# Gated delta rule: two heads in one 128x128 tile at every level of the triangular inverse, the odd head's chunk reversed

**Trace summary.** The page is one execution under the profiler, slowest core; times in us unless marked ns, Lnnn a source line. Parts: engine busy times, 40 slices in busy tenths (PEclk is TensorE's granted clock), DMA queues, the critical chain, the costliest instruction groups (busy, mean ns, idle before and its releaser), DMA issues.

```text
span 464.0 us, 6257 instructions; the slowest of 8 cores (457.3 to 464.0 us)
## 1 busy us (share of the span) xinstructions
PE 418.9 (90%) x2120; PEld 308.4 (66%) x2120; DVE 358.2 (77%) x744; ACT 229.3 (49%) x447; POOL 83.7 (18%) x74
## 2 busy tenths in 40 slices
PE   4879998799999999899998899999988989897892
PEld 1656886599888998788886788954545544454440
DVE  3964899973576647979869677554699999999995
ACT  3613634321433326645475255522468667676771
POOL 3330024165014240255402141000000000000000
PEclk9788999999999999999999799999999999999997
DMA  7992413321270306684669636659999999999500
GB/s 227 306 337 74 102 56 90 85 50 47 75 200 0 92 2 181 188 238 120 179 187 257 180 105 183 177 145 310 345 299 325 332 292 291 300 275 310 184 0 23
DMA packets 12954, 83.16 MB, mean 179 GB/s; under 512 B 1526, under 2 KB 1654, under 8 KB 3450
## 3 DMA queue, kind: packets, MB, share of 16 engines
q1 hardware_dynamic: 12922, 82.76, 59.2%
HBM read 82.49 MB, written 0.26 MB: 178 GB/s over the span
## 4 chain that ended last, share of the span: by engine, by line
PE 56%; DVE 38%; issue 2%; ACT 1%; DMA 1%; POOL 1%; DVEq 0%; SPq 0%; ACTq 0%
DVE w_l L1251 11%; DVE w_l L1258 10%; PE acc L481 5%; PE acc L427 4%; PE gb L631 4%; PE gb L613 4%; PE acc L457 4%; PE acc L429 4%; PE acc L428 4%; PE acc L458 4%; PE acc L459 4%; PE gb L628 3%; DVE ytap L1652 2%; PE gb L857 2%; PE fb L668 1%
## 5 line engine op out<-in xcount | busy, mean ns | idle before, releaser
L875 ACT CAST w_h<-ring 128x512 fp32r<-128x512 f32 x276 | 157.3, 617 | 109.8 <-PE acc L459 51.0
L1251 DVE TENSOR_TENSOR w_l<-ring,w_h 128x512 fp32r<-128x512 f32 x138 | 101.0, 732 | 27.5 <-ACT w_h L875 27.0
L1258 DVE TENSOR_TENSOR w_l<-ring,w_h 128x512 fp32r<-128x512 f32 x138 | 101.3, 734 | 13.9 <-ACT w_h L875 13.7
L1209 POOL TENSOR_TENSOR olev<-lt,cst 128x512 f32<-128x512 f32 x24 | 40.9, 1711 | 136.5 <-DVE lt L1393 78.6
L427 PE MATMUL acc<-xg_h,w_h 128*128 128x512 f32 x112 | 47.7, 426 | 2.1 <-DVE w_l L1251 2.1
L457 PE MATMUL acc<-w_h,xw_h 128*128 128x512 f32 x96 | 43.8, 456 | 4.5 <-DVE w_l L1251 4.5
L429 PE MATMUL acc<-xg_h,w_l 128*128 128x512 f32 x112 | 44.8, 400 | 0.0
L428 PE MATMUL acc<-xg_l,w_h 128*128 128x512 f32 x112 | 44.7, 399 | 0.0
L457 PE MATMUL acc<-w_h,rT_h 128*66 128x512 f32 x88 | 35.8, 407 | 9.1 <-DVE w_l L1251 7.4
L458 PE MATMUL acc<-w_l,xw_h 128*128 128x512 f32 x96 | 38.7, 404 | 0.0
L459 PE MATMUL acc<-w_h,xw_l 128*128 128x512 f32 x96 | 38.5, 401 | 0.0
(11 more groups left out here) (277 smaller groups left out, 709.9 us busy)
## 6 DMA issues: line engine op xcount, KB each, us to landing
ring<-wstream_in SPq DMA_DIRECT2D x74, 1024.0 KB, 6.7
x_in<-xT_in SPq DMA_DIRECT2D x4, 512.0 KB, 8.7
ring<-wstream_in SPq DMA_DIRECT2D x2, 512.0 KB, 9.4
cst<-consts_in SPq DMA_DIRECT2D x1, 768.0 KB, 13.4
xres<-xres_in SPq DMA_DIRECT2D x1, 264.0 KB
gf<-gf_in SPq DMA_DIRECT2D x1, 264.0 KB
amask<-amask_in SPq DMA_DIRECT2D x1, 256.0 KB, 23.7
out<-res SPq DMA_DIRECT2D x2, 128.0 KB, 2.4
```

The lines of the kernel that those rows point to most:

```text
L875: act.copy(w_h[place(p)][:, piece_half(hf)], piece_raw(p, hf)).then_inc(sig["hi_ok"], 1)
L1209: pool.tensor_tensor(olev[lev % 2][:, :, :], lt[:, :, :], tiles(cst[:, C_LEV + lev, :]), ALU.mult)\
L1251: dve.tensor_tensor(w_l[place(p)][:, c], piece_raw(p, 0), w_h[place(p)][:, c].bitcast(F32), ALU.subtract)\
L1258: dve.tensor_tensor(w_l[place(p)][:, c], piece_raw(p, 1), w_h[place(p)][:, c].bitcast(F32), ALU.subtract)\
```

**Timings so far.**

| | us |
|---|---|
| median of 3 executions (463.29 to 463.82) | 463.71 |
| the profiled execution | 465.87 |
| its span, slowest core (core 4) | 464.0 |
| spans of the 8 cores | 457.3 to 464.0 |
| PE busy / DVE busy / ACT busy / POOL busy | 418.9 / 358.2 / 229.3 / 83.7 |

**Task.**

```
qa, ka = l2norm(...); beta = sigmoid(...); g = -exp(a_log) * softplus(...)
gc = cumsum(g in the chunk)                     # log decay
kb = k * beta;  vb = v * beta
decay = exp(where(tril, gc[c] - gc[s], -inf))
L  = where(strict, (kb @ k.T) * decay, 0)       # strictly lower triangular
Tm = inverse(eye + L)
u  = Tm @ vb;  w = Tm @ (kb * exp(gc))
for each chunk:                                 # S is the state of a head, 128 x 128
    v_new = u - w @ S
    o = (q * exp(gc)) @ S + ((q @ k.T) * decay) @ v_new
    S = S * exp(g_last) + (k * exp(g_last - gc)).T @ v_new
```

**Change tried.**

**Two heads to a tile.** The even head keeps its order of tokens; for the odd head of a pair, the tokens of each chunk are reversed (`silu` writes k and v of odd units backwards; masks, cumulated decays and the end of a chunk follow). The lower triangle of an odd head is then an upper one, so the level masks of both heads fit in one 128x128 tile: `lt` and `olev` shrink from 4 tiles to 2. `lt` is made in two parts and added (one more DVE instruction a chunk, 256 elements).

**A level.** PE loads one stationary tile for both heads and streams 2 x 64 = 128 columns, a block of the one head and a block of the other in turn (`interleaved`). Each group of 4 matmuls of 64 columns becomes 2 of 128. The update of `xi` and `xt` stays two DVE instructions of 256 elements. X as a stationary operand must be that of both heads in one tile, so ACT makes it (`xs`, from `xt`) ahead of its copy of Z (`zx`), in levels 1 to 5: 20 copies of 256 elements more. The six cleared tiles and their memsets are gone.

**Constants.** Masks move to a tile of their own, `msk` (13 x 64 KB = 832 KB), over the memory of `x_sq`; SP waits for `rstat_mm` and loads it behind the fetch of half 7. The first constants shrink from 768 to 192 KB.

**Columns.** Since the odd heads run backwards, PE reverses beta and the log decays of those heads (`reverse_columns`, 2 matmuls), DVE puts them in place (3 copies at the head of `key_norms`), and the sums in the chunk follow (`decay_sums`, 3 matmuls in place of 1, two gaps later). POOL's `prep(0, 0)` now waits for those copies; `forget_columns` moves ahead of it.

```diff
-                    for h in range(H):
-                        mm = pe.matmul(gb[0][:, 64 * h:64 * h + 64], olev[lev % 2][:, h, :], half1(xi[:, h, :], lev, 0),
+                    for i in range(2):
+                        mm = pe.matmul(gb[0][:, P * i:P * i + P], olev[lev % 2][:, i, :], interleaved(xi, lev, i),
                                        start=True, stop=True)
...
                     if lev < NLEV - 1:
-                        for h in range(H):
-                            pe.matmul(gb[1][:, 64 * h:64 * h + 64], xt[:, h, :], half1(zlev[lev][:, h, :], lev, 0),
-                                      start=True, stop=True)
-                    for h in range(H):
-                        mm = pe.matmul(gb[2][:, 64 * h:64 * h + 64], zlev[lev][:, h, :], half1(xt[:, h, :], lev, 1),
-                                       start=True, stop=True)
+                        for i in range(2):
+                            pe.matmul(gb[1][:, P * i:P * i + P], xs[:, i, :], zx[:, i, :], start=True, stop=True)
+                    for i in range(2):
+                        mm = pe.matmul(gb[2][:, P * i:P * i + P], zx[:, i, :], interleaved(xt, lev, i), start=True, stop=True)
...
+        def interleaved(t, lev, i=None):
+
+            b = 1 << lev
+            ap = t[:, :, :]
+            blocks = P // (2 * b) * (2 if i is None else 1)
+            return bass.AP(ap.tensor, ap.offset + P * (i or 0), [list(ap.ap[0]), [2 * b, blocks], [2 * P + b, 2], [1, b]])
...
             def a_z(lev):
                 def go(c):
+                    if lev < NLEV - 1:
+                        act.wait_ge(sig["xt0_ok" if lev == 1 else "xt_ok"], c + 1 if lev == 1 else 6 * c + lev - 1)
+                        act.copy(xs[:, :, :].rearrange("p i (g w b) -> p (i g) w b", w=2, b=1 << lev), interleaved(xt, lev))
                     act.wait_ge(sig["z_mm"], 6 * c + lev)
-                    if c == 0 and lev == 1:
-                        act.wait_ge(sig["z_ok0"], 1)
-                    act.copy(half(zlev[lev][:, :, :], lev, 0), packed(gb[0], lev)).then_inc(sig["z_ok"], 1)
+                    act.copy(zx[:, :, :], gb[0][:, 0:2 * P].rearrange("p (i c) -> p i c", i=2)).then_inc(sig["z_ok"], 1)
...
-                    pool.tensor_tensor(olev[lev % 2][:, :, :], lt[:, :, :], tiles(cst[:, C_LEV + lev, :]), ALU.mult)\
+                    pool.tensor_tensor(olev[lev % 2][:, :, :], lt[:, :, :], tiles(msk[:, M_LEV + lev, :], 2), ALU.mult)\
...
-                rk_decay(lt, 1, c).then_inc(sig["lt_ok"], 1)
+                if c == 0:
+                    dve.wait_ge(sig["q_done"], 2 * H - 1)
+                link(rk_decay(lambda h: (xi if h % 2 else lt)[:, h // 2, :], 1, c, False))
+                dve.tensor_tensor(lt[:, :, :], lt[:, :, :], xi[:, 0:2, :], ALU.add).then_inc(sig["lt_ok"], 1)
...
-                        v = half(xi[:, :, :], lev, 0)
+                        v = interleaved(xi, lev)
                         dve.tensor_tensor(v, v, packed(gb[1], lev), ALU.subtract).then_inc(sig["xi_ok"], 1)
...
             for q in range(2, HALVES):
                 fetch(q)
+                if q == 7:
+                    sp.wait_ge(sig["rstat_mm"], 1)
+                    sp.dma_start(msk[:, :, :], masks_d.rearrange("p (n c) -> p n c", c=P)).then_inc(sig["cst_in"], 16)
...
+            def reverse_columns():
+
+                pe.wait_ge(sig["colx"], 1)
+                pe.wait_ge(sig["cst_in"], 32)
+                for n, src in enumerate((bet[:, 2, :, :], g16[:, :, :])):
+                    pe.matmul(fb[1][:, 8 * n:8 * n + 8], msk[:, M_REV, :], src[:, :, 1::2], start=True, stop=True)
+
+            def decay_sums():
+
+                pe.wait_ge(sig["brk_ok"], 1)
+                for w in range(2):
+                    pe.matmul(fb[1][:, 16 + 8 * w:24 + 8 * w], msk[:, M_TRI + w, :], bet[:, 1, :, w::2], start=True, stop=True)
+                pe.matmul(fb[1][:, 32:36], msk[:, M_TRI, :], g16[:, LAST, :], start=True, stop=True).then_inc(sig["gc_mm"], 1)
...
                 dve.wait_ge(sig["stat_mm"], H)
+                rev = fb[1][:, 0:16].rearrange("p (n t i) -> p n t i", n=2, t=NT)
+                dve.tensor_copy(bet[:, 2, :, 1::2], rev[:, 0])
+                dve.tensor_copy(bet[:, 1, :, 0::2], g16[:, :, 0::2])
+                dve.tensor_copy(bet[:, 1, :, 1::2], rev[:, 1]).then_inc(sig["brk_ok"], 1)
...
-            pool.wait_ge(sig["rstat_mm"], 1)
-            for z in zlev[1:]:
-                pool.memset(z[:, :, :], 0.0)
             pool.memset(state[:, :, :], 0.0).then_inc(sig["z_ok0"], 1)
...
+            pool.wait_ge(sig["colx"], 1)
+            forget_columns()
+            pool.wait_ge(sig["cst_in"], 32)
             for j in range(2):
                 row_columns(j)
                 prep(0, j)
-            forget_columns()
```

More of the change, by code:

```diff
@@ L104, with x_at, xt_at @@
 UNITS = [a for a0 in (A_K, A_V, A_FK, A_FV) for a in range(a0, a0 + H)]
[L106 to L107 removed]
+C_ID, C_ONE, C_FOLD = 0, 1, 2
+NCONST = 3
+M_TRI, M_NEG, M_REV, M_LEV0, M_LEV = 0, 2, 4, 5, 6
+NMASK = M_LEV + NLEV
+def x_at(h):
+    return 2 * (h % 2) + h // 2
+def xt_at(h):
+    return 2 * (1 - h % 2) + h // 2
 FOLD_NARROW = slice(P - NARROW, P)
@@ L135 @@
     "small_mm": "narrow products, turned and both parts added", "colu_ok": "softplus arguments", "eb_done": "exp(-beta), then exp(-|u|)",
-    "abs_ok": "|u|", "ea_ok": "exp(a_log)", "colx": "log decays", "gc_mm": "their sums within the chunk",
+    "abs_ok": "|u|", "ea_ok": "exp(a_log)", "colx": "log decays in token order", "gc_mm": "their sums within the chunk",
     "gcc_ok": "those sums, then their exp", "stat_mm": "sums of squares of a head of k",
-    "brk_ok": "beta / |k|", "gcl_ok": "high, then low parts of the row columns, two", "gcols_ok": "all columns",
+    "brk_ok": "log decays as the heads run, then beta / |k|", "gcl_ok": "high, then low parts of the row columns, two", "gcols_ok": "all columns",
     "fcols_ok": "steps to the forget columns",
@@ L292, in four, with packed, chunk_end, by_pair @@
             return b[:, :].rearrange("p (h c) -> p h c", h=H)
[L294 to L303, removed]
+        def interleaved(t, lev, i=None):
[3 more added lines that the diff above has]
+            return bass.AP(ap.tensor, ap.offset + P * (i or 0), [list(ap.ap[0]), [2 * b, blocks], [2 * P + b, 2], [1, b]])
+        def packed(bk, lev):
+            return bk[:, 0:2 * P].rearrange("p (g w b) -> p g w b", w=2, b=1 << lev)
+        def chunk_end(bk):
+            return bk[:, :].rearrange("p (i x) -> p i x", i=2)[:, :, P - 1:P + 1]
+        def by_pair(ap):
+            return ap.rearrange("p (i w) -> p i w", w=2)
         def prm_col(name, n):
@@ L534, in gap @@
                         narrow_turn()
+                    if u == H + 2 and q == 2:
+                        reverse_columns()
                     if 3 <= u < H + 3 and q == (2 if u == H + 2 else 0):
                         square_sums(u - 3)
[L537 to L540, removed]
+                    if u == 7 and q == 2:
+                        decay_sums()
                 return gap
@@ L1573, in _ @@
             dve.wait_ge(sig["o_mm"], 1)
-            link(dve.tensor_tensor(per_head(o_a[:, :]), four(gb[0]), heads(ec16[:, LAST, :]), ALU.mult))
+            link(dve.tensor_tensor(per_head(o_a[:, :]), four(gb[0]), heads(ec16[:, NT, :]), ALU.mult))
             link(dve.tensor_tensor(o_a[:, :], o_a[:, :], gb[2][:, :], ALU.add))
@@ L1797 @@
     consts[:, C_ONE] = 1.0
-    consts[:, C_TRI] = row <= colm
-    consts[:, C_NEGT] = np.where(colm >= row, 0.0, NEG)
+    masks = np.zeros((P, NMASK, P), np.float32)
+    masks[:, M_TRI] = row <= colm
+    masks[:, M_TRI + 1] = row >= colm
+    masks[:, M_NEG] = np.where(colm >= row, 0.0, NEG)
+    masks[:, M_NEG + 1] = np.where(colm <= row, 0.0, NEG)
+    masks[:, M_REV] = row + colm == P - 1
     consts[:, C_FOLD] = (colm >= HALO) & (colm < ROWS) & (row % OWN == colm - HALO)
@@ L1803 @@
         b = 1 << lev
-        consts[:, C_LEV + lev] = (row // (2 * b) == colm // (2 * b)) & (row % (2 * b) < b) & (colm % (2 * b) >= b)
+        block = row // (2 * b) == colm // (2 * b)
+        even_, odd_ = (block & (row % (2 * b) < b) & (colm % (2 * b) >= b), block & (row % (2 * b) >= b) & (colm % (2 * b) < b))
+        if lev == 0:
+            masks[:, M_LEV0], masks[:, M_LEV0 + 1] = odd_, even_
+        else:
+            masks[:, M_LEV + lev] = even_ | odd_
     def everywhere(v, n=P):
```

75 lines of the change are left out of this document (44 added, 31 removed).

**Estimate beforehand.** PE bounds the levels, paying per record for weight loads; DVE bounds after 304 us. Levels -27.9, ACT +0.4, DVE losses +1.9, heads -0.2, stage 1 -0.1 give -25.9 us: 437.8 us, forecast range 435 to 443.

**Outcome.** Change in run time: -5.2%.

The changed kernel takes 439.13 us (median of 4 runs, 437.9 to 441.13) where the kernel before took 463.73 beside it: a ratio of 0.9476, 95% interval 0.9439 to 0.9512. Run again in a later group it gave 439.65 us and 0.9449 (0.9425 to 0.9473). The gain is 24.6 us; 25.9 was forecast. Each ratio in this text is to the kernel before, run in the same group. Some executions are slower with the cores of one half of the chip at a lower clock (in the later group 449.52 and 451.12 us), and the ratios leave them out, while the medians in us are of all executions. The profiled execution took 438.86 us, with a span of 437.1 on its slowest core, against 464.0 before.

The account below looks back on a forecast made before the run.

Parts of the forecast that it names:

- the loss in chunk 2: Levels of chunk 2: DVE becomes the late engine, PE waits 1.85 us instead of 0.59, and 1.2 us are lost.
- PE's records, 27.9 us: Levels on PE: 17 groups of x4 with 128 columns save 6.96 us a chunk, 27.9 us for four.
- the 0.7 that they lack: Levels of chunks 1 and 3: 0.7 us charged for both together, as loss to DVE's other work.
- ACT, 0.4 us: Levels on ACT: the second copy is hidden with 0.2 us of room; 0.4 us charged in case ACT comes later.
- The rival in which ACT paces the levels: Levels: ACT's second copy late or held by `xt`, 0.3 to 0.5 us a level, 443 to 448 us; chance 0.15.
- the relay: Levels: ACT and DVE release each other in a ring; 1.3 us more a level cancels the gain; chance 0.02.
- Stage 1, -0.1 us: Stage 1: its gains and costs sum to -0.1 us, between -2.1 and +1.0.
- (b): Stage 1: `prep(0, 0)` leaves 62.23, where it slowed `kv` and the low part after it; -1.6 us.
- (c): Stage 1: `key_norms` starts with 3 copies; +0.4 us.
- (d): Stage 1: `prep(0, 0)` runs beside 14 tiny DVE steps and holds two; +2.0 us, between 0 and 2.9.
- (a): Stage 1: memsets at 25.59 are gone, so DVE's tiny steps beside them get shorter; -1.0 us.
- Chunk heads and stage 3: Heads: an added addition and link against a shorter `xt`, four times -0.05 us; stage 3 unchanged to 0.5 us.

Follow-up runs that it names:

- experiment 3: Changed kernel with POOL's four products for chunk 3 rows waiting for chunk 2's Z of level 6: 436.26 us; same edit in old kernel: 464.31 us.
- Experiment 1: Changed kernel with each 128-column matmul of the levels issued as two of 64 columns, all else the same: 462.14 us, ratio 0.9936.
- experiment 5: Changed kernel again: 439.65 us; with POOL's first two chunk 0 products after DVE's 14 tiny steps: 438.94 us; with six more POOL memsets: 439.4 us.
- the last two versions: Changed kernel with POOL's chunk 3 products and DVE's products `at` both later: 434.51 us; the same with the convolution taps moved earlier: 433.31 us.
- `xs` three times: Changed kernel with two more 256-element copies on ACT in each of 19 levels: 441.6 us, ratio 0.9498.
- `olev` twice: Changed kernel with POOL's level product done twice in levels 3 to 6, first into a spare tile: 439.51 us, ratio 0.9462.
- the rows of all chunks later: Changed kernel with POOL's four products for the next chunk's rows waiting for Z of level 6 in chunks 0, 1 and 2: 440.02 us.

**Why the prediction came out as it did.**

**Which step failed: the loss in chunk 2.** It was put at 1.2 us (DVE needs 14.05 us for the block, PE 12.2, so PE waits 1.85 instead of 0.59). Counted as it was, from 0.4 us ahead of `xi` at 191.71, DVE's 14.05 ends at 205.36; PE went on at 205.33. That half was exact, as was the shorter block (13.3 forecast, 13.07 measured), though not for the reason given: `olev` takes 0.73 us and not 0.55, and what the second one frees is filled by a third low part beside POOL's products. PE needed 0.5 us less than counted, so the wait was 2.35. What was not charged at all is the clock, at half for some 3 us behind this wait. The chunk's levels gained 3.49 us (42.98 to 39.49), so the loss against 6.96 was 3.5 and not 1.2. Taking POOL's products out of the block gives 3.05 back, where in the old kernel the same edit gives 0.8 (42.98 to 42.18): at least 2.25 us of the loss come from the products and the clock behind the wait (experiment 3).

**PE's records, 27.9 us.** This term held. Chunk 0, where nothing is lost, gained 7.01 us for the 6.96 forecast; chunks 1 and 3 gained 6.7 and 6.5, and the 0.7 that they lack was charged. With experiment 3's edit in both kernels the levels are 25.9 us apart, and chunk 2 still gains only 5.74, of which its three remaining waits explain 0.8. Experiment 1 brings the old levels back by records alone. A record costs 0.105 us at 64 columns and 0.09 to 0.11 at 128, and no more than that at a single column: the norm sums of stage 1, 16 records of 128x1, take 1.84 us with the end of the last. So it is not paid by the column. That its price is the weight load, and not another fixed cost of a record, no run separates; every one of these records loads 128 columns of weights. The Trainium skill (TensorE: Matmul & The Clock Gate, LDWEIGHTS) puts such a load at 107 ns, and the trace's figures agree.

**ACT, 0.4 us.** The copy hides, so the step stands, but its room was mis-sized. Forecast was 0.2 us ahead of the first weight load, 0.4 ahead of X Z; measured to X Z it is 0.8 in chunk 2, where it was forecast, and 0.36 to 0.65 in chunk 0. The two copies were sized well (0.66 us from the start of `xs` to the end of `zx`, 0.64 counted). But in level 3 of chunk 2 ACT was free sooner, so that `zx` ends 1.10 us behind the start of Z and not 1.5; and in level 4 four transposes stand ahead of X Z, which starts 2.29 us behind Z and not 1.9. The rival in which ACT paces the levels, and with it the relay, is out: even two copies more cost only 2 us.

**Stage 1, -0.1 us.** It was nearer to -1.0 (experiment 5), within the bounds given. (b) is right: from the fourth `kv` to the fifth it is 4.64 us for 6.32, and the fourth starts at 60.80 and takes 0.69 us. (c) and (d) were put at 2.4 us and measured 1.9: the copies start 0.07 us apart, 0.2 in all, and the held steps cost 1.7 (experiment 5): 1.05 and 0.96 us beside POOL's products for steps of 0.18. The Trainium skill (GPSIMD Engine Reference, Key points) names contention of GpSimd with VectorE instructions that have two SBUF inputs, and the trace agrees. (a) is right on its chain, 4.28 for 5.24 us, but `rms_row` itself is only 0.4 us earlier on average (30.9 over the ten profiles, 31.25 over two), since DVE gets the norm sums at 25.7 to 27.5 us where it was 25.6 and 26.5. Whether that is the edits' doing or chance was not tried. In the first pair of profiles the stage gained 1.75 us, perhaps more than it owes to the edits: from 33 to 37 us the clock was full in one and half in the other. PE's rows came at 77.3 us, earlier than the forecast 79 by more than the 1 us allowed. The masks cost nothing, as forecast: issued at 42.5 us, landed 7.4 us later, first needed by PE at 65.7.

**Chunk heads and stage 3.** Heads: -0.2 forecast, -0.1 measured. Stage 3, from DVE's first step on the last chunk's output (`o_a`) to the end of its last instruction: 155.22 us, and 156.68 in the first profile of the kernel before, 155.23 in the second. So nothing, as forecast; the first pair of profiles alone would show 1.5 us.

**The sum.** -23.7 (levels), -1.0, -0.1 and 0 make -24.8, for 24.6 measured between the medians and 25.9 forecast. Two errors cancelled in part, which is luck: the levels were forecast 1.9 us too good (2.3 in chunk 2, less the 0.4 for ACT that was not needed) and stage 1 about 0.9 too bad, as far as its spread of 1 us lets one tell.

**What to carry to other kernels.**

Where a row shows that an engine pays for records and not for elements, pack two problems into one record; but before booking the gain, set each stretch of the engine that comes next against the new, shorter need, and look which optional work of a third engine falls into that stretch. Moving such work (here four products of POOL by some 10 us, four products of DVE by two gaps) gave 5 us more; the first of the two moves, 3 us here, had been worth 0.6 in the old kernel. And a wait of 2 us on PE should be priced with what PE does behind it.

**What was not expected of the hardware.**

A wait of the same length does not always cost the same. In the head of chunk 3 PE waits 2.17 us in every profile but the last two versions'. In nine of twelve the first record behind it is at half clock (1.2 GHz, 512 columns in 0.79 to 0.80 us) and in three at full clock (0.49 to 0.50), the code being the same there. In two of these three (`xs` three times, and experiment 5's run with the later products) the clock fell some 1 us behind the wait all the same and stayed at half for about 3 us, as it did in chunk 2; only with `olev` twice did it stay full. PE in the four microseconds behind the wait, in the changed kernel and with `olev` twice:

```profile
238.30:242.30 4.00, 3.87 (x12) 0.50 0.40 90
```

```profile
240.90:244.90 4.00, 3.88 (x21) 1.00 0.42 100
```

Twelve records against 21, and 39.4 against 37.75 us for the chunk's levels, with 38.94 and 38.33 in the two that fell later: up to 1.65 us hang on it, more than on most of the edits above. What decides between the three was not found. Behind waits of 1.1 to 1.5 us (the last two versions) and of 1.76 (the rows of all chunks later, chunk 0) the clock stayed full. Two profiles of one kernel can differ by this alone, and single times of the changed kernel lie up to 3 us apart, so a step is best judged by its own stretch of the trace.
